# Spreading the RWKV finishing stage over the gate products of an eight-core diffusion backbone

## What was changed

The finishing stage is gone as a stage of its own. Its inputs are allocated ahead of the first norm and loaded in it, behind the norm's inputs and the ring's first four units. Its work is placed inside the gates' stage: the head-mean products and the up-projection are issued by TensorE after set units of the stage (`SUMS_AFTER`, `SQUARES_AFTER`, `UP_AFTER`), in three pieces of 6, 6 and 4 channel tiles, and ScalarE and VectorE do their parts after set channel tiles. The two units of `gd` come first in the stage, not last, and the ring takes its units in that order. All arithmetic stays the same.

```diff
-def finish_rwkv(nc, io, gd, y):
...
-            sync.dma_start(self.raw[:, u % self.SLOTS, :], self.dram[u]).then_inc(self.loaded[u % self.SLOTS], 16)
+            sync.dma_start(self.raw[:, u % self.SLOTS, :], self.dram[self.order[u]]).then_inc(self.loaded[u % self.SLOTS], 16)
...
 def norm_own(...):
             if ws:
                 ws.load(sync)
+            if fi:
+                fi.load(sync, io)
...
+class FinishInputs:
+    def __init__(self, nc, ctx):
+        sb = lambda s, *shape: ctx.enter_context(nc.sbuf_tensor("f_" + s, [P, *shape], F32))
+        self.own = sb("own", N_GROUPS, PAIRS, 2, NO)
+        self.head_mean, self.gain, self.shift = sb("head_mean", P), sb("gain", NJ), sb("shift", NJ)
+        self.g_up, self.eps = sb("g_up", 2, D), sb("eps", 3)
+        self.loaded = nc.alloc_semaphore("f_loaded")
+    LOADS = 16 * 6
+    def load(self, sync, io):
+        sync.dma_start(self.own[:], io["own_out"].rearrange("g p a s t -> p g a s t")).then_inc(self.loaded, 16)
+        for dst, src in ((self.head_mean, "head_mean"), (self.gain, "ln_g"), (self.shift, "ln_b"), (self.g_up, "g_up"),
+                         (self.eps, "eps")):
+            sync.dma_start(dst[:], io[src]).then_inc(self.loaded, 16)
...
+def gates_own(nc, io, ws, h, z, gated_a, gate_b, fi, y):
+    PIECES = ((0, 6), (6, 12), (12, 16))
+    SUMS_AFTER, SQUARES_AFTER, UP_AFTER = {2: 0, 6: 1, 10: 2}, {5: 0, 9: 1, 13: 2}, {18: 0, 24: 1, 30: 2}
...
         def _(pe):
+            def finish_after(r):
+                if r in SUMS_AFTER:
+                    n = SUMS_AFTER[r]
+                    pe.wait_ge(fi.loaded, fi.LOADS)
+                    if n:
+                        pe.wait_ge(centred, n)
+                    pe.matmul(of(0, n), fi.head_mean[:], o[:, tiles(n), :], start=True, stop=True).then_inc(summed, 1)
+                if r in SQUARES_AFTER:
+                    n = SQUARES_AFTER[r]
+                    pe.wait_ge(squared, n + 1)
+                    if n:
+                        pe.wait_ge(log_done, n)
+                    pe.matmul(of(1, n), fi.head_mean[:], sq_of(n), start=True, stop=True).then_inc(square_sums, 1)
+                if r in UP_AFTER:
+                    n = UP_AFTER[r]
+                    pe.wait_ge(*((centred, 3), (log_done, 3), (gate_used, 1))[n])
+                    a, b = PIECES[n]
+                    for j in range(a, b):
+                        for e in range(2):
+                            last = pe.matmul(of(n % 2, n)[:, j - a, :], fi.g_up[:, e, j * P:(j + 1) * P], gd[:, e, :],
+                                             start=(e == 0), stop=(e == 1))
+                    last.then_inc(up_done, 1)
+            for e in range(2):
+                ws.product(pe, e, ps[:, e, 1, 0:WIDE], h, WIDE).then_inc(ws.used, 1)
             for i in range(KT // 2):
+                u = 2 + UNITS * i
...
                 last.then_inc(ws.used, 1)
+                finish_after(u)
...
-                        ws.product(pe, UNITS * i + 2 * s + e, ps[:, s, e, 0:WIDE], h, WIDE).then_inc(ws.used, 1)
-            pe.wait_ge(sig_done, 2 * KT)
-            for e in range(2):
-                ws.product(pe, UNITS * KT // 2 + e, ps[:, e, 1, 0:WIDE], h, WIDE).then_inc(ws.used, 1)
+                        ws.product(pe, u + 2 * s + e, ps[:, s, e, 0:WIDE], h, WIDE).then_inc(ws.used, 1)
+                        finish_after(u + 2 * s + e)
...
         def _(act):
             for n in range(KT):
...
+                if n == 0:
+                    log(0)
+                if n == 1:
+                    square(1)
+                if n == 2:
+                    log(1)
+                    square(2)
+                if n == 3:
+                    log(2)
+                    take_root()
...
         def _(dve):
             for n in range(KT):
...
+                if n == 1:
+                    centre(1)
+                if n == 2:
+                    centre(2)
+                if n == 4:
+                    normalise()
+                if n == 6:
+                    gate(0)
+                if n == 8:
+                    gate(1)
+                if n == 10:
+                    gate(2)
```

More of the change, by code:

```diff
@@ L1573, with __init__ @@
 class WeightRing:
     SLOTS = 4
-    def __init__(self, nc, ctx, dram):
-        self.dram, self.count = dram, dram.shape[0]
+    def __init__(self, nc, ctx, dram, order):
+        self.dram, self.order, self.count = dram, order, len(order)
         self.raw = ctx.enter_context(nc.sbuf_tensor("own_w", [P, self.SLOTS, KT * P], F32))
@@ L1610, in product, with norm_own @@
         return last
-def norm_own(nc, io, name, x, n, groups, gain, scale, shift, out, x_dram=None, out_dram=None, stored=None, ws=None):
+def norm_own(nc, io, name, x, n, groups, gain, scale, shift, out, x_dram=None, out_dram=None, stored=None, ws=None, fi=None):
     QUARTERS, KQ = 4, KT // 4
@@ L1769, in _ @@
                 dve.tensor_tensor(out, out, ps[:, j % 2, 2, 0:NO], ALU.mult).then_inc(conv_done, 1)
-def gates_own(nc, io, ws, h, z, gated_a, gate_b, gd):
+class FinishInputs:
[11 more added lines that the diff above has]
+            sync.dma_start(dst[:], io[src]).then_inc(self.loaded, 16)
@@ L1775, in gates_own @@
+def gates_own(nc, io, ws, h, z, gated_a, gate_b, fi, y):
     UNITS = 5
+    PIECES = ((0, 6), (6, 12), (12, 16))
+    SUMS_AFTER, SQUARES_AFTER, UP_AFTER = {2: 0, 6: 1, 10: 2}, {5: 0, 9: 1, 13: 2}, {18: 0, 24: 1, 30: 2}
     with ExitStack() as ctx:
+        sb = lambda s, *shape: ctx.enter_context(nc.sbuf_tensor("g_" + s, [P, *shape], F32))
         sem = lambda s: nc.alloc_semaphore("g_" + s)
         ws.stage(UNITS * KT // 2 + 2)
-        sig = ctx.enter_context(nc.sbuf_tensor("g_sig", [P, 2, NO], F32))
+        sig, gd, sq, root = sb("sig", 2, NO), sb("gd", 2, NO), sb("sq", 6, NO), sb("root", NJ, NO)
@@ L1780, in gates_own @@
         ps = ctx.enter_context(nc.psum_tensor("g_ps", [P, 2, 3, 512], F32))
-        sig_done, gated = sem("sig"), sem("gated")
+        f_ps = ctx.enter_context(nc.psum_tensor("f_ps", [P, 2, 512], F32))
+        sig_done, gated, gd_done = sem("sig"), sem("gated"), sem("gd_done")
+        summed, centred, squared, square_sums, log_done, rooted, up_done, step, gate_used = (
+            sem(n) for n in ("summed", "centred", "squared", "square_sums", "log", "rooted", "up", "step", "gate_used"))
         block = ctx.enter_context(nc.Block())
+        by_pair = fi.own[:].rearrange("p g a s t -> p (g a) s t")
@@ L1784, in _ @@
+        o, bonus = by_pair[:, :, 0, :], by_pair[:, :, 1, :]
+        tiles = lambda n: slice(*PIECES[n])
+        of = lambda bank, n: f_ps[:, bank, 0:(PIECES[n][1] - PIECES[n][0]) * NO].rearrange("p (j t) -> p j t", t=NO)
+        sq_of = lambda n: sq[:, 0:PIECES[n][1] - PIECES[n][0], :]
         @block.sync
@@ L1786, in _ @@
             ws.load(sync)
+        @block.gpsimd
+        def _(pool):
+            pool.memset(y[:, :, NO:], 0.0)
         @block.tensor
         def _(pe):
+            def finish_after(r):
[22 more added lines that the diff above has]
+                ws.product(pe, e, ps[:, e, 1, 0:WIDE], h, WIDE).then_inc(ws.used, 1)
             for i in range(KT // 2):
+                u = 2 + UNITS * i
                 for s in range(2):
@@ L1793, in _ @@
                         pe.wait_ge(gated, 2 * (i - 1) + s + 1)
-                    last = ws.product(pe, UNITS * i, ps[:, s, 0, 0:WIDE], z, WIDE, first=s * ZT, tiles=ZT)
+                    last = ws.product(pe, u, ps[:, s, 0, 0:WIDE], z, WIDE, first=s * ZT, tiles=ZT)
                 last.then_inc(ws.used, 1)
+                finish_after(u)
                 for s in range(2):
@@ L1798, in _, with square, log, take_root @@
                         pe.wait_ge(sig_done, 4 * (i - 1) + 2 * (s + 1))
+                    else:
+                        pe.wait_ge(gd_done, s + 1)
                     for e in (1, 2):
-                        ws.product(pe, UNITS * i + 2 * s + e, ps[:, s, e, 0:WIDE], h, WIDE).then_inc(ws.used, 1)
-            pe.wait_ge(sig_done, 2 * KT)
-            for e in range(2):
-                ws.product(pe, UNITS * KT // 2 + e, ps[:, e, 1, 0:WIDE], h, WIDE).then_inc(ws.used, 1)
+                        ws.product(pe, u + 2 * s + e, ps[:, s, e, 0:WIDE], h, WIDE).then_inc(ws.used, 1)
+                        finish_after(u + 2 * s + e)
         @block.scalar
         def _(act):
+            def square(n):
+                act.wait_ge(centred, n + 1)
+                if n:
+                    act.wait_ge(square_sums, n)
+                act.activation(sq_of(n), y[:, tiles(n), 0:NO], ACT.Square).then_inc(squared, 1)
+            def log(n):
+                act.wait_ge(square_sums, n + 1)
+                act.activation(root[:, tiles(n), :], of(1, n), ACT.Ln, bias=fi.eps[:, 1:2]).then_inc(log_done, 1)
+            def take_root():
+                act.wait_ge(log_done, 3)
+                act.activation(root[:], root[:], ACT.Exp, scale=-0.5).then_inc(rooted, 1)
```

(42 more changed lines are left out.)

## What the kernel has to compute

```python
(u_b, u_c, u_x, r, k, v, wd_f, wd_b, ad_f, ad_b, gd, gate_a, gate_b) = jnp.split(h @ w_in, cuts, axis=-1)
y_a = _short_conv(u_b, u_c, u_x, conv_w, w_out_a, rows)
...
o = (outs[0] + outs[1]).astype(jnp.float32)
mu = jnp.mean(o, axis=-1, keepdims=True)                  # per head of 64 channels
var = jnp.mean(jnp.square(o - mu), axis=-1, keepdims=True)
o = ((o - mu) * lax.rsqrt(var + GN_EPS)).astype(r.dtype)
o = o * ln_g.reshape(H_B, HEAD_DIM) + ln_b.reshape(H_B, HEAD_DIM)
o = o + bonus[0] + bonus[1]
g = jax.nn.sigmoid(gd) @ g_up                             # 256 -> 2048 channels
y_b = (o.reshape(b_, t_, D_B) * g) @ w_o
...
merged = jax.nn.sigmoid(gate_a) * y_a + jax.nn.sigmoid(gate_b) * y_b
x = x + gt1 * (merged @ w_mix)
```

## Baseline

| | |
|---|---|
| time, median of 3 | 2764.59 us (2755.83 to 2768.18) |
| profiled execution | 2751.52 us |
| its span on the slowest core (core 6) | 2749.8 us |
| TensorE (PE) busy | 2376.3 us, 86% |
| VectorE (DVE) busy | 1344.6 us, 49% |
| ScalarE (ACT) busy | 621.1 us, 23% |
| loads of the weight ring | 114 x 1024.0 KB, median 5.5 us to landing |
| mean DMA rate over the span | 185 GB/s |

### Its profile

How to read it: one execution, slowest core, us unless ns; L and a number is a source line. 1 busy time by engine, 2 the same in 40 slices (tenths; PEclk the granted TensorE clock), 3 DMA queues, 4 the chain that set the end, 5 groups by cost and what they waited for, 6 DMA issues and landing times. The chain is left out here.

```text
span 2749.8 us, 61224 instructions; the slowest of 8 cores (2725.2 to 2749.8 us)
## 1 busy us (share of the span) xinstructions
PE 2376.3 (86%) x27526; PEld 1993.6 (73%) x27526; DVE 1344.6 (49%) x2409; ACT 621.1 (23%) x1068; POOL 431.6 (16%) x404
## 2 busy tenths in 40 slices
PE   4675989999986999999999967999697769999997
PEld 2555989999974888888888867999597734444443
DVE  4764777777433545555654632100111954444443
ACT  2231211222234444444444410000100100000001
POOL 0101000000002332342232310000000023333331
PEclk9887999999997999999999978999898979999998
DMA  8747777667541001001100016688585479999995
GB/s 273 254 139 243 256 249 259 236 242 259 164 159 41 29 21 48 31 20 48 48 28 22 8 31 217 215 292 292 172 290 191 157 233 341 339 339 339 339 340 185
DMA packets 105892, 507.94 MB, mean 185 GB/s; under 512 B 19376, under 2 KB 32272, under 8 KB 57760
## 3 DMA queue, kind: packets, MB, share of 16 engines
q1 hardware_dynamic: 73408, 311.92, 33.2%
q0 software_dynamic: 24640, 173.62, 18.5%
q10 hardware_dynamic: 7584, 18.48, 1.8%
HBM read 482.49 MB, written 21.50 MB: 183 GB/s over the span
## 5 line engine op out<-in xcount | busy, mean ns | idle before, releaser
L130 PE MATMUL kvr_ps<-h_hi,kvr_w_hi 128*128 128x320 f32 (+1 forms) x1280 | 310.9, 308 | 60.0 <-DVE kvr_w_lo L119 59.3
L2217 DVE CUSTOM_DVE_ANT_0 e_prod<-e_u,e_h_ps 128x1024 f32<-128x1024 f32 x160 | 195.4, 1221 | 278.8 <-DMA e_u<-in_u_tab,e_ids 264.4
L130 PE MATMUL kvr_ps<-h_lo,kvr_w_hi 128*128 128x320 f32 (+1 forms) x1280 | 307.8, 306 | 0.0
L130 PE MATMUL kvr_ps<-h_hi,kvr_w_lo 128*128 128x320 f32 (+1 forms) x1280 | 307.6, 305 | 0.0
L142 DVE CUSTOM_DVE_ANT_0 kvr_prod<-kvr_ada,cond_rows 128x2048 f32<-128x2048 f32 x128 | 292.8, 2288 | 2.2
L2148 PE MATMUL e_o_ps<-e_v,e_act 128*80 128x512 f32 x640 | 287.5, 592 | 0.5 <-DVE e_act L2208 0.5
L130 PEld LDWEIGHTS kvr_ps<-h_hi,kvr_w_hi 128*128 128x128 f32 x1280 | 224.1, 192 | 66.7 <-DVE kvr_w_lo L119 36.1
L130 PEld LDWEIGHTS kvr_ps<-h_hi,kvr_w_lo 128*128 128x128 f32 x1280 | 224.6, 192 | 0.0
L130 PEld LDWEIGHTS kvr_ps<-h_lo,kvr_w_hi 128*128 128x128 f32 x1280 | 224.5, 192 | 0.0
L1317 POOL TENSOR_TENSOR r_m_l<-r_m,r_masks 128x768 f32<-128x768 f32 x80 | 156.2, 1955 | 430.0 <-PE r_bank L916 202.3
L119 DVE TENSOR_TENSOR kvr_w_lo<-kvr_w_raw,kvr_w_hi 128x1024 fp32r<-128x1024 f32 x96 | 117.4, 1223 | 205.2 <-ACT kvr_w_hi L115 205.2
(11 more groups left out here) (354 smaller groups left out, 4000.5 us busy)
## 6 DMA issues: line engine op xcount, KB each, us to landing
own_w<-in_w_own SPq DMA_DIRECT2D x114, 1024.0 KB, 5.5
kvr_ada<-in_w_ada_rows SPq DMA_DIRECT2D x64, 1024.0 KB, 6.4
kvr_w_raw<-in_w_kvr SPq DMA_DIRECT2D x96, 512.0 KB, 7.0
fr_rows<-in_w_ada_rows SPq DMA_DIRECT2D x20, 1024.0 KB, 8.4
s_kv<-kvr_out ACTq DMA_DIRECT2D x32, 416.0 KB, 2.5
fr_ada<-in_w_ada_early SPq DMA_DIRECT2D x12, 1024.0 KB, 11.8
r_kv<-s_kv SPq DMA_DIRECT2D x28, 416.0 KB, 4.0
x_in<-in_x SPq DMA_DIRECT2D x16, 320.0 KB, 12.2
```

Of the source, the lines that this page charges most:

```text
L130: last = pe.matmul(out[:, bank, 0:t1 - t0], w, x[:, slot * UK + k, t0:t1], start=(slot == 0 and k == 0 and n == 0), stop=(slot == 1 and k ...
L2217: dve.tensor_tensor_reduce(prod[:], u[:, t % SLOTS, half * HALF_D:(half + 1) * HALF_D], h_ps[:, half, :], 1.0, 0.0, ALU.mult, ALU.add, sco ...
```

## Timing with the edit

The kernel now needs 0.96% less time.

The kernel became faster: the ratio of after to before is 0.9904, with a 95% interval of 0.9878 to 0.993. That is 26.5 us of 2762.8, the median of before's five comparable executions (2755.83 to 2768.18). Those of after took 2732.89, 2736.51 and 2738.61 us; three further ones, in which one die of the chip ran at a lower clock whatever the kernel, lift the plain median of all six to 2773.8 us.

A forecast was written before the change was run, and what follows sets the result against it. The prediction took TensorE to set the pace and the finishing stage to lie wholly on the path: 37.9 - 1.6 - 12.3 + 2.8 = 26.8 us saved, 2764.6 - 26.8 = 2738 us, range 2728 to 2749.

The forecast's parts named there:

- The removed pause: Between last gate product and first merge product: the finishing stage costs 37.9 us, all on the path, and goes.
- The passes that stay on TensorE: Inside the gates' stage: head-mean passes, 2 x 2.5 = 5.0 us, and 64 up-projection passes, 7.3 us, still cost 12.3 us.
- The boundary: Between gates and merge: a hand-over of 1.6 us remains, as where the convolution hands over to the gates.
- The clock term: First merge unit: 6.5 us after the pause against 3.7 us before it; without the pause 2.8 us come back.
- The weight ring: Gates' stage: the weight stream loses a pause that filled its four slots, but at 0.86 of the engines keeps up.
- The table loads: ScalarE: about five more table loads of 1.3 us, which may cost TensorE a microsecond or two.
- The way to the other side: Gates' stage: waits drop TensorE's clock; 15 of 42 units at 6.5 us lose 42 us, about 2780 us; slower 0.03.

## Review

### Why the prediction was right, and where its terms were off

I had forecast 2738 us: a pause of 37.9 us goes, 1.6 us of hand-over and 12.3 us of passes stay, and 2.8 us come back from TensorE's clock.

**The main cause is that TensorE no longer pauses between the gates' products and merge.** On the slowest core the pause went from 37.9 us to 1.33 us. The finishing stage's products did not vanish: they lengthened the gates' stage from 151.0 us (1782.62 to 1933.65) to 161.8 us (1789.07 to 1950.83), and merge, which now starts at full clock, went from 61.4 to 58.7 us. That is 36.59 - 10.73 + 2.67 = 28.53 us on this core. On the mean of the cores it is 26.3 us, from 248.1 to 221.8 us between the gates' and mix's first products, and the ratio of the whole times gives 26.5 us.

**Where the gain comes from.** With only the early loads put in, and the stage left whole, the kernel ran at 0.9933 of before (0.9914 to 0.9953), and the stretch between these two products was 17.4 us shorter: the fetch of 3.4 MB of inputs (1280 KB of the scan's output, 2048 KB of up-projection weights, small constants), asked for only when the stage began, was two thirds of the gain. The other 8.9 us are the spreading. The whole times alone do not part the two, as the intervals 0.9914 to 0.9953 and 0.9878 to 0.993 overlap; the stretch does, with 230.5 to 230.9 us against 221.8 us on every core. The whole stage with its inputs there takes 18.8 us; spread, its 76 passes take 10.7 us of gate time, the hand-over 1.3 us, and 2.1 us of low clock on merge's first unit disappear: 18.8 - 10.7 - 1.3 + 2.1 = 8.9 us.

**The removed pause (37.9 us) was right, but it was the worst core's.** The eight cores of before paused between 34.2 and 37.9 us, 36.0 us on average, chiefly because the inputs landed at different times: from the last gate product to the first head-mean product it was 14.5 to 18.2 us, and from there to merge 19.1 to 19.7 us. Taking the slowest core's row was right for that core and about 2 us generous for the kernel.

**The passes that stay on TensorE (12.3 us) were mis-sized a little.** They measured 11.3 us: 4.3 us for the twelve head-mean passes, for which I had estimated 5.0 us, and 7.0 us for the 64 up-projection passes, estimated 7.3 us. Half a microsecond of it was given back, most of it by a wait of 0.45 us ahead of the down-projection that is gone, so that the gates' stage grew by 10.7 us.

**The boundary (1.6 us) measured 1.33 us**, and the one between convolution and gates stayed at 1.57 us.

**The clock term (2.8 us) was right: 2.7 us on the slowest core, 2.4 us on the mean of the cores.** That it is the clock was shown by keeping TensorE busy in the old pause with products that nobody reads: the first merge unit fell from 6.5 to 3.85 us and the centring's products from 4.63 to 2.42 us. The granted clock on merge's first microseconds was 0.50 before and 1.00 after. The Trainium skill describes this in "TensorE: Matmul & The Clock Gate", section "Part 1: The HAM clock gate (the "warmup" mystery)": "the default state is throttled, and activity releases the throttle." The trace agrees: 0.50 (1.2 GHz) after an idle stretch, 1.00 (2.4 GHz) once products run again.

**That the sum came within half a microsecond is luck.** On the mean of the cores it is 36.0 - 1.3 - 10.7 + 2.4 = 26.4 us. Against that, the forecast had the pause 1.9 us too long and what stays on TensorE 1.6 us too long, and the two errors cancel. The mechanism and the order of the terms owe nothing to this.

**The weight ring kept up, as forecast.** The stage demands a 1 MB unit each 3.6 us and TensorE never waited for one; the DMA share over the stage fell from 0.85 to 0.79. The inputs loaded in the first norm cost the way to the gates some half a microsecond, hardly clear of the scatter: on the mean of the cores it took 139.1 to 139.5 us in the three kernels without these early loads and 139.7 to 140.1 us in the three with them.

**The table loads cost nothing, where I had allowed a microsecond or two.** ScalarE has exactly five instructions more (1073 against 1068), which are table loads (eight in the gates' stage, where the gates' and the finishing stage had three), and 6.0 us more busy time, all in gaps: TensorE was busy 160.93 of 161 us. The Trainium skill, "ScalarE: Activation LUTs", section "What ACT_TABLE_LOAD costs", has about 1283 ns for the load itself; the trace shows 1.28 us for each. By that page a switch also costs a drain of about 1380 ns. In this trace none is seen on either side of the load: one activation ends at 1844.19, the load runs from 1844.21 to 1845.49, and the next activation begins at 1845.50. The measurement decides: here a switch costs 1.28 us.

**The way to the other side did not come about.** I had feared that waits in TensorE's stream would keep its clock down for many units, 42 us. In the kernel after there is no such wait. Where one was forced, by issuing the same loads only at the gates' start, it lasted 6.2 us on the slowest core, halved the clock for some 4 us and cost 2.1 us beyond itself; on the eight cores it cost 1.8 to 3.2 us beyond itself.

**What stays open.** From mix's first product to the end, a part that was not changed, the cores took 716.7 us on average before and 720.2 us after. The profiled executions of the other kernels do not tie this to the change: with the chain spread in the gates' stage it was 717.1 us with late loads and 715.5 us with the down-projection last, and with the stage left whole 717.5 us with early loads and 719.1 us with the pause kept busy. So it looks like scatter between executions; what sets it is not known.

### What to carry to other kernels

When a short stage sits between two stages of dense products, first ask what its inputs are waiting for: loads that depend on nothing recent can be issued several stages earlier, and here that alone gave 17 of the 26 us between the gates and mix for a small edit. Then count which of its instructions the pacing engine really has to execute; the rest fits into gaps of the idle engines in the stage ahead, and the cost that stays is those passes alone. Price a pause by its length and by the slow products behind it, and read its length on all cores, not on one.

### What the runs showed that I had not expected

The clock fell without a long pause. With the down-projection last, TensorE did 64 passes of the 80-column up-projection, then idled 1.31 us before merge, and merge's first 2.6 us ran at a granted clock of 0.56 on the slowest core; on seven of the eight cores the first merge unit took 5.5 us and not 3.8 us. In the kernel after, it did 128-column gate products, idled 1.33 us, and the clock stayed at 1.00. The idle time is the same and what came ahead differs. But the kind of product alone does not decide it: the eighth core of the same execution did the same products and idled the same 1.31 us, and its clock stayed at 1.00. What decides it, these runs do not settle.

The filler products in the old pause, whose result nobody reads, were not enough on every core either. Where the inputs landed later than the filler lasted, the centring's products were partly slow again: on core 6 of that run the inputs came 19.2 us after the sigmoid, TensorE idled 3.46 us behind the filler, and the passes had a median of 856 ns; on core 3 the inputs came at 16.4 us, it idled 0.75 us, and the median was 566 ns.
